# One-hot tables in quads of four tokens in an 8-core diffusion step kernel

## The chip, the cores and the metric

The kernel runs on the 8 cores of one Trainium2 chip. Every core runs the same program on its own inputs: three cores take the prompt, five the latent tokens, and each core finishes 52 tokens of its own. The metric is device time in microseconds of the slowest core; lower is better.

TensorE (PE) multiplies matrices, VectorE (DVE), ScalarE (ACT) and GpSimd (POOL) work element by element, and SyncE's queue (SPq) issues most of the DMAs. For each matmul TensorE first loads a stationary operand of 128 rows by up to 128 columns (a weight load, PEld) and then streams the columns of a moving operand past it.

## The reference, cut to what matters

The model has two layers. Each is a mixer followed by a PEER channel mixer, which retrieves experts by product keys. Only the PEER mixer of layer 0 matters here:

```python
q = (xb @ w_q).reshape(TOKEN_BLOCK, PEER_HEADS, 2, PEER_DKEY // 2)
s = jnp.einsum('thpd,hpnd->thpn', q, sub_keys)          # 128 keys on either side
...
top_s, pos = lax.top_k(cand, PEER_TOPK)                 # 16 experts for each of 8 heads
idx = jnp.take_along_axis(cidx, pos, axis=-1)           # idx = i1 * 128 + i2
g = jax.nn.softmax(top_s, axis=-1)
act = jax.nn.gelu(jnp.einsum('thkd,td->thk', u_tab[idx], xb))
return jnp.einsum('thk,thkd->td', g * act, v_tab[idx])
```

There are 16,384 experts in `u_tab` and `v_tab`, with rows of 1024. A token picks 8 x 16 = 128 of them, so it has 128 triples of a first key number i1, a second key number i2 and a weight g.

## The kernel before

In layer 0 the kernel doesn't gather experts: it multiplies all 16,384 with all 256 tokens. A loop `for n in range(P)` has 128 steps; step n handles the 128 experts whose second key number is n. On TensorE a step has 24 matmuls of 256 columns (eight blocks of the model width, three products of high and low parts each, `products`, L969) for U times x, and 12 matmuls of 512 columns (`v_tile`, L969) that add V times the weighted activations of the step before to four PSUM banks. ACT and POOL, or ACT and DVE, split the table's rows in high and low parts: `us` by ACT (L2210) and DVE (`u_part`, L1724), `vs` by ACT (L2229) and POOL (L517). ACT computes the gelu (L2232), DVE multiplies it by the dense weights `wd` (L1746), ACT and DVE split that product in `gs` (L2234, L1751).

`wd` holds, for each token and each expert, the weight with which the token picked it, zero for nearly all. It is built 16 second key numbers (`SLICE`) at a time, in groups of 8 tokens (`BUILD`), so a slice takes 32 groups (`NG`). For one group:

- DVE's `onehots(g)` writes three bf16 tables, with the 128 picks of a token on the partitions. `ohE` (L1704) is 1 where the slice's number equals i2, `ohA` (L1707) is 1 where one of 128 numbers equals i1, and `ohB` (L1711) is `ohE` times the weight, which is kept as a sum of three bf16 parts. The number table they are compared with, `rep16`, repeats every number 8 times; it is filled once at the start (L1328). In all of them the token is the last, fastest index. So for one token, two neighbouring numbers stand 8 bf16 elements, 16 bytes, apart.
- TensorE's `group(g)` (L951) has 8 matmuls, one for each token: the token's `ohA` is the stationary operand (128 columns), its `ohB` the moving one (3 parts x 16 = 48 columns). DVE's `dense(g)` (L1719) adds the three parts out of PSUM into `wd`.
- The first slice is built ahead of the loop by `first_group(g)` (L960): 24 matmuls a group, one for each token and part, of 16 columns, added up in PSUM; ACT copies the result (L2217).

All other seven slices are built inside the loop, two groups in a step, for steps 0 to 111: 224 groups, 1,792 matmuls. The last 16 steps (112 to 127) build nothing.

The order of the work is written out by hand. In a step TensorE issues the first half of U's matmuls, `group(g)`, the second half, the first half of V's (`v_tile`, t = 0), `group(g + 1)`, and the rest of V's; in odd steps the last part also waits for POOL's `v_lo`, as it then hands the table's ring slot back. DVE's order in a step is `onehots(g + 1)`, `u_part(n + 1)`, `dense(g)`, the product with the gelu, `onehots(g + 2)`, the low part `g_lo`, `dense(g + 1)`. The one-hot tables and the PSUM banks are double buffered: `onehots(g)` waits for `w_ready` of group g - 2, `group(g)` for `onehots` of g and `w_copied` of g - 2. SPq streams the tables, 2 MB for two steps, into a ring of three slots.

Of the kernel before, what the change touches and what calls it, by code (L numbers as in the profile page):

```python
# [22 lines left out]
BF16 = mybir.dt.bfloat16  # L23
F32R = mybir.dt.float32r
ALU = mybir.AluOpType
# [4 lines left out]
P = 128  # L30
# [26 lines left out]

BUILD = 8
NG = T // BUILD
PER_STEP = NG // SLICE  # L60
# [123 lines left out]
def build(nc, io):  # L184
    with ExitStack() as ctx:
        def sb(name, shape, dt=F32):
            return ctx.enter_context(nc.sbuf_tensor(name, shape, dt))
# [15 lines left out]
        mine = sb("mine", [P, TILES, HALO])  # L203
        rep16 = sb("rep16", [P, P * BUILD], BF16)
        ones = sb("ones", [P, P])
# [30 lines left out]
        gs = sb("gs", [P, 2, 2, T], F32R)  # L236
        ohA = sb("ohA", [P, 2, P, BUILD], BF16)
        ohE = sb("ohE", [P, 2, SLICE, BUILD], BF16)
        ohB = sb("ohB", [P, 2, 3, SLICE, BUILD], BF16)
        xs = sb("xs", [P, 2, KD, T], F32R)  # L240
# [328 lines left out]
        def _(pe):  # L569
# [377 lines left out]
            def group(g):  # L947
                pe.wait_ge(s("onehots"), g + 1)
                at_least(pe, "w_copied", g - 1)
                for t in range(BUILD):  # L950
                    ins = mm(psum[:, WBANK[g % 2], 3 * SLICE * t:3 * SLICE * (t + 1)], ohA[:, g % 2, :, t],  # L951
                             ohB[:, g % 2].rearrange("p m n t -> p (m n) t")[:, :, t], start=True, stop=True)
                ins.then_inc(s("w_ready"), 1)

            def first_group(g, back=False):
                pe.wait_ge(s("onehots"), g + 1)
                at_least(pe, "w_copied", g - 1)
                for t in range(BUILD):
                    for m in range(3):
                        ins = mm(psum[:, WBANK[g % 2], SLICE * t:SLICE * (t + 1)], ohA[:, g % 2, :, t],  # L960
                                 ohB[:, g % 2, m, :, t], start=m == 0, stop=m == 2)
                        if back and (t, m) == (0, 0):
                            hand_back(ins)
                ins.then_inc(s("w_ready"), 1)
# [269 lines left out]
        def _(dve):  # L1234
# [79 lines left out]
            for n in range(2):  # L1314
# [11 lines left out]
                if n == 0:  # L1326
                    norm_rows("norm0")
            L(V.tensor_copy(rep16.rearrange("p (n t) -> p n t", t=BUILD), bc(iota[:], BUILD)))  # L1328
            L(V.tensor_scalar(keepb[:], cols[:, COLS["b_in"]:COLS["b_in"] + 24], col("keep"), None, ALU.mult))
# [370 lines left out]
            def onehots(g):  # L1700

                tok, first, par = g % NG * BUILD, g // NG * SLICE * BUILD, g % 2
                at_least(dve, "w_ready", g - 1)
                V.tensor_tensor(ohE[:, par], rep16[:, first:first + SLICE * BUILD].rearrange(  # L1704
                    "p (n t) -> p n t", t=BUILD), sel16[:, 1, tok:tok + BUILD].unsqueeze(1).to_broadcast(
                    [P, SLICE, BUILD]), ALU.is_equal).then_inc(s("onehot_i2"), 1)
                V.tensor_tensor(ohA[:, par], rep16.rearrange("p (n t) -> p n t", t=BUILD),  # L1707
                                sel16[:, 0, tok:tok + BUILD].unsqueeze(1).to_broadcast([P, P, BUILD]), ALU.is_equal)
                dve.wait_ge(s("onehot_i2"), g + 1)
                sh = [P, 3, SLICE, BUILD]  # L1710
                V.tensor_tensor(ohB[:, par], ohE[:, par].unsqueeze(1).to_broadcast(sh),  # L1711
                                sel16[:, 2:5, tok:tok + BUILD].unsqueeze(2).to_broadcast(sh),
                                ALU.mult).then_inc(s("onehots"), 1)

# [823 lines left out]
```

## Time and profile before

| | us |
|---|---|
| median of 3 runs | 2193.69 |
| the runs | 2192.27, 2193.69, 2267.61 |
| the profiled execution | 2198.14 |
| its span, slowest core (core 0) | 2196.3 |
| spans of the eight cores | 2183.5 to 2196.3 |

| engine | busy us | share |
|---|---|---|
| PE | 1990.3 | 91% |
| PEld (weight loads) | 1510.8 | 69% |
| DVE | 1292.2 | 59% |
| ACT | 681.1 | 31% |
| POOL | 625.5 | 28% |

Matmuls are pipelined, so a matmul's listed duration is longer than its share of TensorE's time. What a matmul costs in a run of matmuls is the distance from its start to the start of the next one. The layer-0 expert loop lies from about 777 to 1681 us of the span, and the first slice's build from 729.7 to 776.2 us.

### The profile page before, as it was taken

Reading aid. Unit: us, or ns where it says so; the run is one execution under the profiler, and the core shown is the slowest. Engines: PE = TensorE matmul, PEld = TensorE weight load, DVE = VectorE, ACT = ScalarE, POOL = GpSimd, SP = SyncE. Lnnn points to the kernel's source line nnn. Section 1 sums busy time; section 2 is a strip of 40 time slices with the busy share of each in tenths; the row PEclk is TensorE's granted clock in tenths of the full one; section 3 lists DMA queues with packets and bytes.
Section 4 is the critical chain, followed back from the end, with each engine's and each line's share of the span. In section 5 each row is a group of like instructions: output and inputs, shape, how many; then the busy total and the mean of one; then the engine's idle time right before and its main releaser. Section 6 shows DMA issues by size and latency. Waiting matters only on the chain.

```text
span 2196.3 us, 30870 instructions; the slowest of 8 cores (2183.5 to 2196.3 us)
## 1 busy us (share of the span) xinstructions
PE 1990.3 (91%) x12208; PEld 1510.8 (69%) x12208; DVE 1292.2 (59%) x2955; ACT 681.1 (31%) x1286; POOL 625.5 (28%) x347
## 2 busy tenths in 40 slices
PE   4999889999899899999999999999999887775896
PEld 1824378888492798988889898888997663422332
DVE  3852754554369777676777767677644765254343
ACT  3412422223141143343333334333354521110000
POOL 0500032211060033333333333333342511104562
PEclk8986789998899689999999999999999899696998
DMA  8651100001545223333333333334345340336994
GB/s 272 202 166 39 77 1 2 1 1 34 191 170 226 82 92 140 154 154 148 131 144 154 154 142 132 149 154 154 136 182 199 140 153 0 122 147 208 305 317 170
DMA packets 35793, 304.32 MB, mean 139 GB/s; under 512 B 5869, under 2 KB 6638, under 8 KB 20546
## 3 DMA queue, kind: packets, MB, share of 16 engines
q1 hardware_dynamic: 20018, 244.67, 30.2%
q0 software_dynamic: 15632, 57.66, 8.2%
q8 instruction: 99, 1.62, 0.3%
q14 instruction: 44, 0.36, 0.1%
HBM read 301.75 MB, written 0.57 MB: 138 GB/s over the span
## 4 chain that ended last, share of the span: by engine, by line
PE 74%; DVE 11%; DMA 9%; ACT 3%; issue 2%; POOL 1%; SPq 0%; DVEq 0%; ACTq 0%; POOLq 0%
PE psum L969 33%; PE psum L951 8%; PE psum L802 7%; DMA ring<-in_u_rows,shared 6%; PE psum L581 5%; PE psum L628 3%; DMA ring<-in_stream 2%; PE psum L960 2%; PE psum L636 2%; PE psum L1096 2%; PE psum L1167 1%; DVE arena L1802 1%; PE psum L1224 1%; DVE arena L1348 1%; PE psum L1075 1%
## 5 line engine op out<-in xcount | busy, mean ns | idle before, releaser
L517 POOL TENSOR_TENSOR vs<-ring,vs 128x1024 fp32r<-128x1024 f32 x128 | 324.3, 2533 | 698.8 <-ACT vs L2229 698.8
L969 PE MATMUL psum<-xs,us 128*128 128x256 f32 x3072 | 417.0, 286 | 0.6 <-ACT wd L2217 0.6
L969 PEld LDWEIGHTS psum<-xs,us 128*128 128x128 f32 x3072 | 395.7, 192 | 11.2 <-issue 0.6
L969 PE MATMUL psum<-vs,gs 128*128 128x512 f32 x1536 | 402.8, 399 | 0.6 <-POOL vs L517 0.6
L969 PEld LDWEIGHTS psum<-vs,gs 128*128 128x128 f32 x1536 | 274.4, 190 | 47.0 <-POOL vs L517 0.8
L951 PE MATMUL psum<-ohB,ohA 128*128 128x48 bf16 x1792 | 209.5, 275 | 0.0
L581 PE MATMUL psum<-ring,condT 128*1 128x512 f32 x352 | 173.0, 653 | 21.2 <-DMA ring<-in_stream 20.9
L951 PEld LDWEIGHTS psum<-ohB,ohA 128*128 128x128 bf16 x1792 | 162.7, 150 | 34.6 <-issue 29.5
L1746 DVE TENSOR_TENSOR shared<-shared,wd 128x256 f32<-128x256 f32 x128 | 82.3, 643 | 176.6 <-ACT shared L2232 176.6
L1719 DVE TENSOR_REDUCE wd<-psum 128x128 f32<-128x384 f32 x224 | 124.6, 556 | 97.7 <-PE psum L951 97.7
L1707 DVE TENSOR_TENSOR ohA<-rep,shared 128x1024 bf16<-128x1024 bf16 x256 | 176.3, 688 | 0.0
L2229 ACT ACTIVATE vs<-ring 128x1024 fp32r<-128x1024 f32 x128 | 136.0, 1062 | 129.2 <-PE psum L969 129.2
L1724 DVE TENSOR_TENSOR us<-ring,us 128x1024 fp32r<-128x1024 f32 x128 | 156.8, 1225 | 7.5 <-ACT us L2210 7.5
L2232 ACT ACTIVATE shared<-psum 128x256 f32<-128x256 f32 x128 | 49.0, 383 | 319.6 <-PE psum L969 319.6
L581 PEld LDWEIGHTS psum<-ring,condT 128*1 128x1 f32 x352 | 30.2, 89 | 152.1 <-issue 146.2
L2210 ACT ACTIVATE us<-ring 128x1024 fp32r<-128x1024 f32 x128 | 134.1, 1048 | 0.0
L1915 DVE SCALAR_TENSOR_TENSOR arena<-ring,psum 128x1024 f32<-128x1024 f32 x52 | 63.5, 1222 | 114.8 <-DMA ring<-in_u_rows,shared 114.8
L1224 PE MATMUL psum<-ring,arena 128*52 128x512 f32 x208 | 106.5, 640 | 0.0
L469 POOL TENSOR_TENSOR us<-ring,us 128x1024 fp32r<-128x1024 f32 x24 | 58.0, 2420 | 158.2 <-ACT us L1974 158.2
L802 PE MATMUL psum<-arena 128*128 128x128 f32 (+1 forms) x640 | 91.3, 301 | 12.5 <-DVE arena L1497 10.0
L628 PE MATMUL psum<-xs,us 128*128 128x256 f32 x576 | 78.7, 298 | 20.7 <-DVE xs L1270 19.5
L802 PEld LDWEIGHTS psum<-arena 128*128 128x128 f32 x640 | 86.6, 216 | 13.1 <-DVE arena L1497 5.3
(453 smaller groups left out, 2763.0 us busy)
## 6 DMA issues: line engine op xcount, KB each, us to landing
ring<-in_stream SPq DMA_DIRECT2D x114, 2048.0 KB, 8.4
ring<-in_dft SPq DMA_DIRECT2D x1, 2048.0 KB, 8.1
arena<-in_filter POOLq DMA_DIRECT2D x1, 1216.0 KB, 8.9
x<-in_x SPq DMA_DIRECT2D x1, 1024.0 KB, 21.4
shared<-in_masks SPq DMA_DIRECT2D x1, 1024.0 KB
arena<-in_window POOLq DMA_DIRECT2D x1, 1024.0 KB, 18.9
ring<-in_u_rows,shared POOLq DMA_INDIRECT x52, 14.4
ring<-in_v_rows,shared POOLq DMA_INDIRECT x52, 14.9
```

Source lines behind the costliest of these rows:

```text
L517: nc.gpsimd.tensor_tensor(vs[:, n % 2, 1, :], table(JOB[("uv", 0)], n)[1], vs[:, n % 2, 0, :].bitcast(F32), ALU.subtract).then_inc(s("v_lo ...
L581: ins = mm(b[0:1, :], condT[:, k:k + 1], w[:, k, :], start=k == 0, stop=k == KD - 1)
L628: ins = mm(b[:, 0:T], w[kw][:, k, :], xs[:, kx, k, :], start=k == 0 and c == 0, stop=k == KD - 1 and c == 2)
L802: ins = mm(b[:, m * n:(m + 1) * n], lhsT(m), rhs(m), start=True, stop=True)
L951: ins = mm(psum[:, WBANK[g % 2], 3 * SLICE * t:3 * SLICE * (t + 1)], ohA[:, g % 2, :, t], ohB[:, g % 2].rearrange("p m n t -> p (m n) t")[ ...
L969: ins = mm(out, a[ka], b[kb], start=start and n == 0, stop=stop and n == 2, skip_group_check=True)
L1224: ins = mm(psum[0:MINE, h, :], adiag[:, n * MINE:(n + 1) * MINE], gathered[:, UBUFS + n % VBUFS, 512 * h:512 * h + 512], start=n == 0, sto ...
L1707: V.tensor_tensor(ohA[:, par], rep16.rearrange("p (n t) -> p n t", t=BUILD), sel16[:, 0, tok:tok + BUILD].unsqueeze(1).to_broadcast([P, P, ...
L1719: V.tensor_reduce(wd[:, g // NG % 2, tok:tok + BUILD, :], psum[:, (5, 7)[g % 2], 0:3 * SLICE * BUILD].rearrange("p (t m n) -> p t n m", t= ...
L1724: V.tensor_tensor(us[:, n % 2, 1, :], table(JOB[("uv", 0)], n)[0], us[:, n % 2, 0, :].bitcast(F32), ALU.subtract).then_inc(s("u_lo"), 1)
L2210: A(us[:, n % 2, 0, :], table(j0, n)[0], ACT.Copy).then_inc(s("u_hi"), 1)
L2229: A(vs[:, n % 2, 0, :], table(j0, n)[1], ACT.Copy).then_inc(s("v_hi"), 1)
```

## The change

The tables are laid out in two quads of four tokens in place of one group of eight. For one token, neighbouring numbers then stand 4 bf16 elements, 8 bytes, apart. `rep16` repeats every number 4 times and is read twice, by a broadcast over the quads. `group` and `first_group` take token t from quad t // 4, place t % 4. The number of matmuls, their columns and their order stay. `ohE` and `ohA` are still one operation each. `ohB` is written in two, one for each quad, of 192 elements in place of 384; only the second one tells TensorE. The three parts' slices, `wd` and all waits stay as they are.

```diff
+QUADS, QUAD = 2, 4
-        rep16 = sb("rep16", [P, P * BUILD], BF16)
+        rep16 = sb("rep16", [P, P * QUAD], BF16)
-        ohA = sb("ohA", [P, 2, P, BUILD], BF16)
-        ohE = sb("ohE", [P, 2, SLICE, BUILD], BF16)
-        ohB = sb("ohB", [P, 2, 3, SLICE, BUILD], BF16)
+        ohA = sb("ohA", [P, 2, QUADS, P, QUAD], BF16)
+        ohE = sb("ohE", [P, 2, QUADS, SLICE, QUAD], BF16)
+        ohB = sb("ohB", [P, 2, QUADS, 3, SLICE, QUAD], BF16)
...
                 for t in range(BUILD):
-                    ins = mm(psum[:, WBANK[g % 2], 3 * SLICE * t:3 * SLICE * (t + 1)], ohA[:, g % 2, :, t],
-                             ohB[:, g % 2].rearrange("p m n t -> p (m n) t")[:, :, t], start=True, stop=True)
+                    q, r = t // QUAD, t % QUAD
+                    ins = mm(psum[:, WBANK[g % 2], 3 * SLICE * t:3 * SLICE * (t + 1)], ohA[:, g % 2, q, :, r],
+                             ohB[:, g % 2, q].rearrange("p m n t -> p (m n) t")[:, :, r], start=True, stop=True)
...
-                        ins = mm(psum[:, WBANK[g % 2], SLICE * t:SLICE * (t + 1)], ohA[:, g % 2, :, t],
-                                 ohB[:, g % 2, m, :, t], start=m == 0, stop=m == 2)
+                        ins = mm(psum[:, WBANK[g % 2], SLICE * t:SLICE * (t + 1)], ohA[:, g % 2, q, :, r],
+                                 ohB[:, g % 2, q, m, :, r], start=m == 0, stop=m == 2)
...
-                V.tensor_tensor(ohE[:, par], rep16[:, first:first + SLICE * BUILD].rearrange(
-                    "p (n t) -> p n t", t=BUILD), sel16[:, 1, tok:tok + BUILD].unsqueeze(1).to_broadcast(
-                    [P, SLICE, BUILD]), ALU.is_equal).then_inc(s("onehot_i2"), 1)
-                V.tensor_tensor(ohA[:, par], rep16.rearrange("p (n t) -> p n t", t=BUILD),
-                                sel16[:, 0, tok:tok + BUILD].unsqueeze(1).to_broadcast([P, P, BUILD]), ALU.is_equal)
+                def places(ap, n):
+                    return ap.rearrange("p (n t) -> p n t", t=QUAD).unsqueeze(1).to_broadcast([P, QUADS, n, QUAD])
+
+                def tokens(part, n):
+                    return sel16[:, part, tok:tok + BUILD].rearrange("p (q t) -> p q t", t=QUAD).unsqueeze(
+                        2).to_broadcast([P, QUADS, n, QUAD])
+                V.tensor_tensor(ohE[:, par], places(rep16[:, first:first + SLICE * QUAD], SLICE), tokens(1, SLICE),
+                                ALU.is_equal).then_inc(s("onehot_i2"), 1)
+                V.tensor_tensor(ohA[:, par], places(rep16[:], P), tokens(0, P), ALU.is_equal)
                 dve.wait_ge(s("onehot_i2"), g + 1)
-                sh = [P, 3, SLICE, BUILD]
-                V.tensor_tensor(ohB[:, par], ohE[:, par].unsqueeze(1).to_broadcast(sh),
-                                sel16[:, 2:5, tok:tok + BUILD].unsqueeze(2).to_broadcast(sh),
-                                ALU.mult).then_inc(s("onehots"), 1)
+                sh = [P, 3, SLICE, QUAD]
+                for q in range(QUADS):
+                    ins = V.tensor_tensor(ohB[:, par, q], ohE[:, par, q].unsqueeze(1).to_broadcast(sh),
+                                          sel16[:, 2:5, tok + QUAD * q:tok + QUAD * (q + 1)].unsqueeze(2).to_broadcast(sh),
+                                          ALU.mult)
+                ins.then_inc(s("onehots"), 1)
```

## Rows read from the trace of the kernel before

**Rows 1.** The page: the chain that ended last, and the granted clock in 40 slices.

```profile
PEclk8986789998899689999999999999999899696998
...
PE 74%; DVE 11%; DMA 9%; ACT 3%; issue 2%; POOL 1%; SPq 0%; DVEq 0%; ACTq 0%; POOLq 0%
```

**Rows 2.** Windows: first slice, steps that build, steps that don't; PE, PEld, DVE, ACT, POOL, clock.

```profile
730.00:776.00 46.00, 46.00 (x766) 45.96 (x765) 34.09 (x92) 10.66 (x37) 0.00 (x0) 0.55 0.14 51
...
1180.00:1280.00 100.00, 100.00 (x721) 89.69 (x720) 71.45 (x154) 39.06 (x55) 34.50 (x14) 1.00 0.38 148
...
1587.00:1700.00 113.00, 113.00 (x674) 93.07 (x672) 47.62 (x70) 50.66 (x76) 39.68 (x18) 1.00 0.51 190
```

**Rows 3.** The chain of waits, 1200 to 1216 us: start, us, what.

```profile
1202.48 0.78 PE psum L951 x8
1203.27 2.85 PE psum L969 x18
1206.11 0.78 PE psum L951 x8
```

**Rows 4.** Timeline of PE: start, duration, line, operands, count, in steps with and without groups.

```profile
1202.33 0.94 PE L951 MATMUL psum<-ohB,ohA 128*128 128x48 bf16 x8
1203.00 0.27 PE L951 MATMUL psum<-ohB,ohA 128*128 128x48 bf16 x1
1203.05 0.48 PE L969 MATMUL psum<-vs,gs 128*128 128x512 f32 x1
...
1605.27 3.04 PE L969 MATMUL psum<-xs,us 128*128 128x256 f32 x24
1608.14 2.91 PE L969 MATMUL psum<-vs,gs 128*128 128x512 f32 x12
1610.89 1.36 PE L969 MATMUL psum<-xs,us 128*128 128x256 f32 x10
```

**Rows 5.** Timeline of DVE: gelu products 104 steps apart, and two of the last steps.

```profile
817.65 0.60 DVE L1746 TENSOR_TENSOR shared<-shared,wd 128x256 f32<-128x256 f32 x1 [1.24 <-ACT shared L2232]
...
1570.96 0.61 DVE L1746 TENSOR_TENSOR shared<-shared,wd 128x256 f32<-128x256 f32 x1 [1.24 <-ACT shared L2232]
...
1597.52 0.72 DVE L1746 TENSOR_TENSOR shared<-shared,wd 128x256 f32<-128x256 f32 x1 [2.26 <-ACT shared L2232]
...
1603.14 0.73 DVE L1746 TENSOR_TENSOR shared<-shared,wd 128x256 f32<-128x256 f32 x1 [2.24 <-ACT shared L2232]
```

**Rows 6.** Timeline in the first slice's build, two groups of 24 matmuls.

```profile
750.52 0.28 ACT L2217 ACTIVATE wd<-psum 128x128 f32<-128x128 f32 x1 [1.16 <-PE psum L960]
750.52 0.23 DVE L1704 TENSOR_TENSOR ohE<-rep,shared 128x128 bf16<-128x128 bf16 x1 [0.34 <-PE psum L960]
...
751.96 0.28 ACT L2217 ACTIVATE wd<-psum 128x128 f32<-128x128 f32 x1 [1.16 <-PE psum L960]
```

**Rows 7.** Timeline of DVE in one step (a second onehots at 1203.88 left out).

```profile
1201.55 0.60 DVE L1746 TENSOR_TENSOR shared<-shared,wd 128x256 f32<-128x256 f32 x1 [1.24 <-ACT shared L2232]
1202.08 0.21 DVE L1704 TENSOR_TENSOR ohE<-rep,shared 128x128 bf16<-128x128 bf16 x1
1202.21 0.68 DVE L1707 TENSOR_TENSOR ohA<-rep,shared 128x1024 bf16<-128x1024 bf16 x1
1202.81 0.35 DVE L1711 TENSOR_TENSOR ohB<-ohE,shared 128x384 bf16<-128x384 bf16 x1
1203.08 0.42 DVE L1751 TENSOR_TENSOR gs<-shared,gs 128x256 fp32r<-128x256 f32 x1
...
1204.88 1.22 DVE L1724 TENSOR_TENSOR us<-ring,us 128x1024 fp32r<-128x1024 f32 x1
1207.00 0.56 DVE L1719 TENSOR_REDUCE wd<-psum 128x128 f32<-128x384 f32 x1 [0.89 <-PE psum L951]
1208.80 0.61 DVE L1746 TENSOR_TENSOR shared<-shared,wd 128x256 f32<-128x256 f32 x1 [1.25 <-ACT shared L2232]
```

**Rows 8.** Timeline of ACT, DVE and POOL: the V split, settled and in an early step.

```profile
1204.72 1.06 ACT L2229 ACTIVATE vs<-ring 128x1024 fp32r<-128x1024 f32 x1 [1.16 <-PE psum L969]
1205.86 2.52 POOL L517 TENSOR_TENSOR vs<-ring,vs 128x1024 fp32r<-128x1024 f32 x1 [4.74 <-ACT vs L2229]
...
786.34 3.76 POOL L517 TENSOR_TENSOR vs<-ring,vs 128x1024 fp32r<-128x1024 f32 x1 [4.90 <-ACT vs L2229]
786.63 1.23 DVE L1724 TENSOR_TENSOR us<-ring,us 128x1024 fp32r<-128x1024 f32 x1
...
788.24 2.32 DVE L1746 TENSOR_TENSOR shared<-shared,wd 128x256 f32<-128x256 f32 x1
...
1600.99 2.41 POOL L517 TENSOR_TENSOR vs<-ring,vs 128x1024 fp32r<-128x1024 f32 x1 [3.21 <-ACT vs L2229]
```

More of the change, by code:

```diff
@@ L58 @@
 BUILD = 8
+QUADS, QUAD = 2, 4
+assert QUADS * QUAD == BUILD
 NG = T // BUILD
@@ L958, in first_group @@
                 for t in range(BUILD):
+                    q, r = t // QUAD, t % QUAD
                     for m in range(3):
-                        ins = mm(psum[:, WBANK[g % 2], SLICE * t:SLICE * (t + 1)], ohA[:, g % 2, :, t],
-                                 ohB[:, g % 2, m, :, t], start=m == 0, stop=m == 2)
+                        ins = mm(psum[:, WBANK[g % 2], SLICE * t:SLICE * (t + 1)], ohA[:, g % 2, q, :, r],
+                                 ohB[:, g % 2, q, m, :, r], start=m == 0, stop=m == 2)
                         if back and (t, m) == (0, 0):
@@ L1327, in _ @@
                     norm_rows("norm0")
-            L(V.tensor_copy(rep16.rearrange("p (n t) -> p n t", t=BUILD), bc(iota[:], BUILD)))
+            L(V.tensor_copy(rep16.rearrange("p (n t) -> p n t", t=QUAD), bc(iota[:], QUAD)))
             L(V.tensor_scalar(keepb[:], cols[:, COLS["b_in"]:COLS["b_in"] + 24], col("keep"), None, ALU.mult))
@@ L1700, in onehots @@
             def onehots(g):
-                tok, first, par = g % NG * BUILD, g // NG * SLICE * BUILD, g % 2
+                tok, first, par = g % NG * BUILD, g // NG * SLICE * QUAD, g % 2
                 at_least(dve, "w_ready", g - 1)
-                V.tensor_tensor(ohE[:, par], rep16[:, first:first + SLICE * BUILD].rearrange(
-                    "p (n t) -> p n t", t=BUILD), sel16[:, 1, tok:tok + BUILD].unsqueeze(1).to_broadcast(
-                    [P, SLICE, BUILD]), ALU.is_equal).then_inc(s("onehot_i2"), 1)
-                V.tensor_tensor(ohA[:, par], rep16.rearrange("p (n t) -> p n t", t=BUILD),
-                                sel16[:, 0, tok:tok + BUILD].unsqueeze(1).to_broadcast([P, P, BUILD]), ALU.is_equal)
-                dve.wait_ge(s("onehot_i2"), g + 1)
-                sh = [P, 3, SLICE, BUILD]
-                V.tensor_tensor(ohB[:, par], ohE[:, par].unsqueeze(1).to_broadcast(sh),
-                                sel16[:, 2:5, tok:tok + BUILD].unsqueeze(2).to_broadcast(sh),
-                                ALU.mult).then_inc(s("onehots"), 1)
+                def places(ap, n):
[6 more added lines that the diff above has]
+                V.tensor_tensor(ohA[:, par], places(rep16[:], P), tokens(0, P), ALU.is_equal)
+                dve.wait_ge(s("onehot_i2"), g + 1)
+                sh = [P, 3, SLICE, QUAD]
[4 more added lines that the diff above has]
+                ins.then_inc(s("onehots"), 1)
             def dense(g):
```

## The prediction

> **What bounds the kernel now.** I began with the page's chain of waits and its clock line [rows 1]: TensorE holds 74% of the chain that ended last, and the clock is high in most slices of the expert loop. The windows [rows 2] then separate three stretches. From 1180 to 1280 us, steps that build two groups each, PE is busy all the time at a granted clock of 1.00 (the 2.4 GHz level) and DVE for 71 of 100 us. From 1587 on, steps that build none, PE is still full. From 730 to 776, the first slice, PE is full too, but at 0.55, so nearly all of it runs at the 1.2 GHz level.
>
> So the price of the groups can be read off the steps. The gelu products at 817.65 and 1570.96 us stand 104 steps apart, 753.31 / 104 = 7.243 us a step; without groups a step takes 5.62 [rows 5]. Two groups cost 1.62 us, one 0.81; the chain gives them 0.78 each [rows 3]. That is 0.10 us for a matmul of 48 columns, while one of 256 columns takes (1608.14 - 1605.27) / 24 = 120 ns and one of 512 columns (1610.89 - 1608.14) / 12 = 229 [rows 4]. Small matmuls are dear here, and whatever they lose falls straight out of the step as long as nothing else fills it.
>
> **What a one-hot matmul spends.** From the first to the eighth start of a group it is 0.67 us in seven steps, 96 ns each; the next matmul, of the f32 kind, starts 0.05 after the eighth [rows 4]. I read this as 49 ns or so of streaming, and 47 of loading weights which, in this bf16 form, isn't hidden behind the stream. The two f32 sizes give (229 - 120) / 256 = 0.43 ns a column, one cycle of 2.4 GHz, and 120 - 107 = 13 ns fixed. So the 48 columns take (50 - 13) / 48 = 0.77 ns each, nearly two cycles.
>
> The first slice is a second witness. A group of 24 matmuls of 16 columns takes 1.44 us there [rows 6], 60 ns each at 1.2 GHz. With a cycle a column that leaves 60 - 13 = 47 ns beside the stream. If at 2.4 GHz a column cost 0.43 too, 96 - 21 = 75 ns would be left beside it: loading would be slower at the faster clock, which makes no sense. Leaving 47 there as well, the columns cost (96 - 47) / 48 = 1.02 ns. Both ways the reads of columns 16 bytes apart are paid with 0.77 to 1.02 ns instead of 0.43, and they look limited by the memory's side, as a cycle of 1.2 GHz is 0.83 ns.
>
> **The change, part by part.**
>
> *The moving operand.* At 8 bytes apart two columns lie where one lay. If it is a count of 16-byte pieces that costs 0.83 ns each, the stream is back at one cycle of 0.42 a column: 48 x 0.42 = 20 ns a matmul. The ends are 0 (8 bytes are as bad as 16; nothing in the trace reads at 8) and 48 x (1.02 - 0.43) = 28. I take 20, by the clock argument. 1,792 matmuls x 20 = 36 us.
>
> *The stationary operand.* The same change of distance, for 128 columns in 47 ns. The ends are 0 (the 47 ns are the same at both clocks and may be fixed) and half of it, 23. No row parts reading from the rest, so I take the middle, 12 to 13: 1,792 x 13 = 23 us.
>
> *The first slice.* At the lower clock 0.83 ns a column is what the array takes itself, so I take no gain. DVE would end it soon anyway: it waits 0.34 of 1.44 us [rows 6], so its part of a group is 1.10, and with 0.07 more (below) the 32 groups can't gain more than 0.27 each, 9 us. The ends are 0 and 9.
>
> *DVE's second write.* `ohE`, `ohA` and `ohB` have 128, 1024 and 384 elements and follow each other at 0.13, 0.60 and 0.27 us [rows 7]: 0.52 ns an element and 0.07 fixed. Two writes of 192 elements cost 0.33 in place of 0.27, so 0.07 a group, 0.13 a step. DVE's work in a step is 7.25 - 0.89 - 1.25 = 5.11 us [rows 7]; 5.24 lies well within 6.7. The waits that it has for TensorE, 2.1 us a step, cover it. Its ends are 0 and, if the cover were gone, 112 x 0.13 = 15 us lost. The one semaphore comes with the second write, so TensorE and the operations queued behind it on DVE get everything 0.07 later. The `ohB` that starts at 1202.81 [rows 7] is used by the group at 1206.1 [rows 3], some 3 us on, so that hurts nobody. In the first slice the 0.34 of waiting hides it.
>
> *`rep16`.* One fill, once, of half the size: at most a third of a microsecond. Nothing.
>
> *What comes next in line.* A step becomes 7.243 - 16 x 0.033 = 6.71 us. U and its group are 0.27 shorter, so the gelu's product comes that much earlier after V's end, while POOL's V split is tied to V's end. Now that split ends at 1208.38, the product starts at 1208.80 [rows 7, 8]: 0.42 apart, then 0.15. With DVE's round starting later in the shorter step, its fp32 subtraction at L1724 slides over POOL's operation. An early step shows the price: POOL took 3.76 instead of 2.41 us, and the gelu's product 2.32 instead of 0.61, ending 0.46 after POOL [rows 8]. I expect this to become the settled pattern, with DVE at 5.24 + 1.0 to 1.7 of being held. It still doesn't reach TensorE: ACT starts V's split 0.20 after the step's start, POOL 1.14 later, and ends by 1.34 + 3.76 = 5.10 at worst. The second half of V, which waits for it in odd steps, begins at 24 x 0.12 + 0.54 + 6 x 0.23 + 0.54 = 5.34. A margin of 0.24 us is left of 2.0, so from about 0.12 more saved in each group on, further savings are given back.
>
> **The sum.** 36 + 23 = 59 us off the profiled execution's 2198.1 gives 2139; against the median of the runs shown, 2193.7, which is 4.4 lower, 2135. My forecast is 2135 us.
>
> **The rivals.**
>
> *Half the relief.* Only the stream, or only the weights, gains: 16 to 20 ns or 13 ns a matmul, 2158 to 2170. For it: the 47 ns beside the stream are the same at both clocks, as a fixed cost would be. Against it: both operands are read from tables of the same layout.
>
> *No relief.* Distance isn't what the 96 ns are made of, or 8 bytes are as bad as 16. Then only DVE's hidden write is left: 2194, give or take 4. For it: no operand anywhere in this trace is read at 8 bytes, and my 0.77 and 1.02 come from two places that don't agree well. Against it: without a charge on the columns the two clocks can't be reconciled. The Trainium skill has a rule that says this rival outright (SBUF — State Buffer, Door 1: The DMA port swizzle): one can stride "for free" up to 8 bf16 elements, which is what the kernel before does. The same passage asks for two hits in each 16-byte line, which 8 elements don't give; the rows side with the second sentence.
>
> *DVE takes over, the slower side.* The place is `onehots`: new patterns with a repeated outer dimension and runs of four. If the bf16 operations lose their half rate, they cost what fp32 ones do, (1.22 - 0.42) / 768 = 1.04 ns an element [rows 7], so 0.52 x 1536 = 0.80 a group more, and DVE's step is 5.11 + 2 x 0.87 = 6.85. Alone that only eats the gain. It decides from 7.24 on, when being held by POOL adds over 0.39; the early step shows up to 1.7. With half of that, 0.85, a step is 7.70: 112 x 0.46 = 51 us more, and in the first slice 32 x (1.10 + 0.87 - 1.44) = 17 more, 2262. Against it: the innermost run stays contiguous and even in number in all operands.
>
> **How the numbers follow.** Full relief, 27 to 50 ns a matmul, 2105 to 2145: 0.53. Half: 0.18. None: 0.22. DVE over the line: 0.07. A measurement of this kernel can tell about 2%, 44 us, from no change, so the line is 2150. Faster is the first case and a sliver of the second, 0.55; slower 0.07; the rest, 0.38, within 2%. The range runs over full, half and no relief: 2108 to 2196. It leaves out 0.07 above, and a few hundredths on either side. The forecast case's own range is 2105 to 2145.
>
> **What the changed kernel's profile would show.** Starts within a group about 63 ns apart, where 80 would be half relief and 96 none; the chain's piece for a group at 0.51 instead of 0.78. Steps of 6.71 us, and 5.62 unchanged from step 112 on. The first slice's groups still 1.44 apart. DVE: `ohA` at 0.68 as before, two `ohB` of about 0.25; above 1.2 for `ohA` it is the slower rival. POOL's split at up to 3.7 in the building steps, with the gelu's product held until 0.46 after it, and no wait of PE for POOL. If PE shows such waits, the margin of 0.24 was wrong; if the starts are 63 ns apart but the step isn't shorter, DVE or POOL took the gain.

## The result and the profile after

The changed kernel takes 2139.22 us (median of 10 runs, 2136.49 to 2249.31) against 2195.6 for the kernel before in the same rounds. The ratio is 0.9744, with an interval of 0.9732 to 0.9755: 2.6% faster, 4 us from the forecast of 2135. (In some executions the cores of one die run at a lower granted clock and take longer; the ratios leave these out, the ranges include them.) The profiled execution took 2142.61 us, its slowest core (core 4) has a span of 2140.7. The total agrees much better than its terms do, and most of what follows is about that.

The page first: the shares of the chain by engine, its largest lines, and the costliest groups (instruction, count | busy us, mean ns | idle before it and its releaser).

```profile
PE 51%; DVE 17%; POOL 11%; ACT 9%; DMA 8%; issue 4%; SPq 0%; DVEq 0%; ACTq 0%; POOLq 0%
...
L519 POOL TENSOR_TENSOR vs<-ring,vs 128x1024 fp32r<-128x1024 f32 x128 | 476.9, 3726 | 485.9 <-ACT vs L2240 485.9
...
L1757 DVE TENSOR_TENSOR shared<-shared,wd 128x256 f32<-128x256 f32 x128 | 225.6, 1763 | 75.1 <-ACT shared L2243 75.1
```

Before, PE held 74% of the chain and POOL 1% [rows 1]. Now PE has 51%, and POOL, DVE and ACT have 37% together. POOL's split of V has a mean of 3.73 us where it took 2.41 to 2.52 in the settled steps [rows 8], and the gelu's product on DVE 1.76 us where it took 0.60. So the relieved TensorE isn't the only bound any more. The chain in two neighbouring steps says who took over (start, us, what):

```profile
1202.75 1.51 PE psum L973 x12
...
1204.28 0.39 ACT shared L2243
...
1204.70 1.81 DVE shared L1757
...
1206.86 0.68 ACT us L2221
...
1207.81 1.05 ACT vs L2240
...
1208.93 3.93 POOL vs L519
...
1212.91 1.20 PE psum L973 x4
```

It leaves PE with the end of U, goes through the gelu (ACT), its product (DVE), the high parts of the next tables (ACT) and V's split (POOL), and comes back to PE over 8 us later. The timeline of the same stretch (start, duration, engine and line, operands, count, idle before and its releaser):

```profile
1202.11 3.92 POOL L519 TENSOR_TENSOR vs<-ring,vs 128x1024 fp32r<-128x1024 f32 x1 [2.89 <-ACT vs L2240]
1202.20 0.54 PE L954 MATMUL psum<-ohB,ohA 128*128 128x48 bf16 x8
...
1202.55 1.22 DVE L1735 TENSOR_TENSOR us<-ring,us 128x1024 fp32r<-128x1024 f32 x1
1202.57 1.68 PE L973 MATMUL psum<-xs,us 128*128 128x256 f32 x12
...
1204.28 0.39 ACT L2243 ACTIVATE shared<-psum 128x256 f32<-128x256 f32 x1 [2.25 <-PE psum L973]
1204.70 1.80 DVE L1757 TENSOR_TENSOR shared<-shared,wd 128x256 f32<-128x256 f32 x1 [0.47 <-ACT shared L2243]
...
1206.54 0.42 ACT L2245 ACTIVATE gs<-shared 128x256 fp32r<-128x256 f32 x1 [1.87 <-DVE shared L1757]
...
1207.32 1.58 PE L973 MATMUL psum<-xs,us 128*128 128x256 f32 x12
1207.81 1.04 ACT L2240 ACTIVATE vs<-ring 128x1024 fp32r<-128x1024 f32 x1
1208.93 3.92 POOL L519 TENSOR_TENSOR vs<-ring,vs 128x1024 fp32r<-128x1024 f32 x1 [2.90 <-ACT vs L2240]
1210.83 0.39 ACT L2243 ACTIVATE shared<-psum 128x256 f32<-128x256 f32 x1 [1.97 <-PE psum L973]
...
1212.02 0.54 PE L954 MATMUL psum<-ohB,ohA 128*128 128x48 bf16 x8
1212.91 1.65 PE L973 MATMUL psum<-vs,gs 128*128 128x512 f32 x6 [0.35 <-POOL vs L519]
...
1217.92 0.39 ACT L2243 ACTIVATE shared<-psum 128x256 f32<-128x256 f32 x1 [2.26 <-PE psum L973]
```

Three readings. First, a group of one-hot matmuls occupies PE from 1202.20 to 1202.57, 0.37 us, where it was 0.72 [rows 4]; within a group the starts are 47 ns apart (96 before). Second, the gelu copies at 1204.28, 1210.83 and 1217.92 are 6.55 and 7.09 us apart: steps alternate. Without any wait a step would be 6.535 (the mean in experiment 7, where no step waits); odd ones of 7.04 to 7.11 us bring the mean to 6.807. Third, the extra half microsecond sits in odd steps, where the second half of V waits for POOL's low part. PE could have begun it at 1212.02 + 0.37 = 1212.39 and does so at 1212.91.

The waits from 900 to 1500 us show how often (us in total, times, longest):

```profile
POOL vs L519 <- ACT vs L2240: 254.3, 88, 2.9
ACT gs L2245 <- DVE shared L1757: 176.7, 89, 2.1
PEld psum L973 <- POOL vs L519: 21.7, 45, 0.5
```

88 steps, 45 waits, 0.48 us each: every second step.

Last, the windows of the three stretches (PE, PEld, DVE, ACT, POOL, clock, DMA share and rate), the answers to [rows 2]:

```profile
731.00:766.00 35.00, 30.06 (x728) 27.38 (x728) 34.91 (x125) 11.34 (x38) 0.00 (x0) 0.54 0.18 60
1000.00:1400.00 400.00, 390.38 (x3060) 342.20 (x3059) 380.13 (x767) 159.70 (x236) 229.51 (x60) 1.00 0.41 157
1530.00:1620.00 90.00, 90.00 (x569) 81.72 (x568) 36.36 (x47) 42.16 (x61) 37.50 (x16) 1.00 0.48 183
```

In the first slice DVE is now the full engine (34.91 of 35) and PE isn't, at the same granted clock of 0.54. In the building steps DVE is busy or held for 95%, where it had 71 of 100 us. The steps that build nothing are as before.

**Where the time went.** Comparing core 0 of both profiles: the building steps went from 808.6 to 760.7 us, 47.9 less (47.1 to 48.0 on the eight cores); from the first slice's start to the first gelu 53.2 became 40.9, 12.3 less; from the gelu of step 112 to that of step 127 it is 84.3 in both. That is 60.2 us. The span of the slowest core is some 56 shorter, 2140.7 (core 4) for 2196.3 (core 0). The rest lies in work that the change doesn't touch: the stretch after the loop is 3 to 12 us longer on most cores and 3.6 shorter on one, the one ahead of the loop between 3.6 longer and 21 shorter. I have no cause for these.

### The profile page after: what moved, and what is told of

Read it like the earlier page. It is cut to its first block, busy times and chain, and to the rows that moved or that the text cites. A ratio compares the mean times of both kernels' runs of the same rounds, so it can differ in the third digit from the quotient of the medians.

```text
span 2140.7 us, 31126 instructions; the slowest of 8 cores (2111.5 to 2140.7 us)
## 1 busy us (share of the span) xinstructions
PE 1907.1 (89%) x12208; PEld 1413.7 (66%) x12208; DVE 1441.6 (67%) x3211; ACT 669.6 (31%) x1286; POOL 778.3 (36%) x347
## 4 chain that ended last, share of the span: by engine, by line
PE 51%; DVE 17%; POOL 11%; ACT 9%; DMA 8%; issue 4%; SPq 0%; DVEq 0%; ACTq 0%; POOLq 0%
PE psum L973 16%; POOL vs L519 10%; PE psum L804 7%; PE psum L583 6%; DMA ring<-in_u_rows,shared 6%; DVE shared L1757 5%; PE psum L630 3%; ACT vs L2240 3%; DMA ring<-in_stream 2%; PE psum L638 2%; ACT us L2221 2%; PE psum L1100 2%; PE psum L1228 1%; PE psum L1171 1%; ACT shared L2243 1%
## 5 line engine op out<-in xcount | busy, mean ns | idle before, releaser
L519 POOL TENSOR_TENSOR vs<-ring,vs 128x1024 fp32r<-128x1024 f32 x128 | 476.9, 3726 | 485.9 <-ACT vs L2240 485.9
L973 PE MATMUL psum<-xs,us 128*128 128x256 f32 x3072 | 416.0, 286 | 0.6 <-ACT wd L2228 0.6
L1757 DVE TENSOR_TENSOR shared<-shared,wd 128x256 f32<-128x256 f32 x128 | 225.6, 1763 | 75.1 <-ACT shared L2243 75.1
L2245 ACT ACTIVATE gs<-shared 128x256 fp32r<-128x256 f32 x128 | 53.7, 420 | 234.9 <-DVE shared L1757 234.9
L954 PE MATMUL psum<-ohB,ohA 128*128 128x48 bf16 x1792 | 122.0, 222 | 0.3 <-DVE ohB L1721 0.3
L954 PEld LDWEIGHTS psum<-ohB,ohA 128*128 128x128 bf16 x1792 | 88.7, 119 | 34.9 <-issue 29.5
L1721 DVE TENSOR_TENSOR ohB<-ohE,shared 128x192 bf16<-128x192 bf16 x512 | 107.0, 249 | 0.0
L558 POOL DMA_INDIRECT ring<-in_u_rows,shared x52 | 49.3, 948 | 150.2 <-DVE shared L1916 99.9
```

The source lines that it names most:

```text
L519: nc.gpsimd.tensor_tensor(vs[:, n % 2, 1, :], table(JOB[("uv", 0)], n)[1], vs[:, n % 2, 0, :].bitcast(F32), ALU.subtract).then_inc(s("v_lo ...
L973: ins = mm(out, a[ka], b[kb], start=start and n == 0, stop=stop and n == 2, skip_group_check=True)
L1757: V.tensor_tensor(gw[:, n % 2, :], gel[:, n % 2, :], wd[:, n // SLICE % 2, :, n % SLICE], ALU.mult).then_inc(s("g_made"), 1)
```

## The experiments

**1. DVE's order.** After the first reading I held the place of `u_part` in DVE's queue responsible: it is the fp32 subtraction that overlaps POOL. Here it comes ahead of the one-hot tables, so that it ends before POOL begins.

```diff
-                if build:
-                    onehots(g + 1)
                 if n + 1 < P:
                     u_part(n + 1)
+                if build:
+                    onehots(g + 1)
```

> The changed kernel with one thing more: in the loop DVE does u_part(n + 1), the fp32 subtraction, ahead of onehots(g + 1) and not behind it, so that it is over when POOL's V split begins. Theory (the hold is a loop: DVE's gelu product is held by POOL's V split, ACT's g_hi and u_hi queued ahead of v_hi come late, POOL starts late, and PE waits for POOL in odd steps): POOL's operation goes from 3.73 us back to 2.4 to 2.5, the gelu product from 1.8 to 2.1 down to 0.6, PE's waits for POOL vanish, the alternation of steps of 6.54 and 7.08 ends at 6.50 to 6.54, and the time is 0.27 to 0.31 x 112 = 30 to 34 us below the changed kernel's: 2105 to 2110. Rival (odd steps are long for another reason: the ring slot's hand-back or TensorE's own reads): steps still alternate and the time stays at 2139.

Measured: the profiled execution took 2145.86 us, against 2142.61 for the change as it is; its 5 runs go from 2145.86 to 2281.17 and allow no ratio. The steps still alternate, 6.53 and mostly 7.03 to 7.11, some up to 7.55; their mean is 6.81 to 6.85 on the eight cores, 6.81 in the changed kernel. Nothing was gained. The timeline (core 0) shows why:

```profile
1206.36 1.21 DVE L1735 TENSOR_TENSOR us<-ring,us 128x1024 fp32r<-128x1024 f32 x1
...
1206.98 3.92 POOL L519 TENSOR_TENSOR vs<-ring,vs 128x1024 fp32r<-128x1024 f32 x1 [2.89 <-ACT vs L2240]
...
1208.23 0.41 DVE L1721 TENSOR_TENSOR ohB<-ohE,shared 128x192 bf16<-128x192 bf16 x2
...
1209.29 2.07 DVE L1757 TENSOR_TENSOR shared<-shared,wd 128x256 f32<-128x256 f32 x1 [0.19 <-ACT shared L2243]
```

The fp32 subtraction is out of the way, and the bf16 writes of the tables hold POOL just as long. POOL ends at 1210.90, 2.26 us after the last `ohB` (1208.64). In the changed kernel it ends at 1206.03, 2.26 after `u_part` (1203.77); before the change at 1208.38, 2.27 after `u_part` (1206.11) [rows 7, 8]. So POOL does its work of 2.3 us only when DVE's whole run of back-to-back operations on SBUF has ended, whichever they are. (With fewer columns for POOL, in experiments 7 and 10, it ends 1.15 and 0.6 us after that run, in 80 of 80 steps on core 0.) Then DVE's next one, the product, waits in turn: it ends at 1211.36, 0.46 after POOL. The Trainium skill (SBUF — State Buffer, Terms) has it that DVE and GpSimd share a port pair by an exclusive lock, and that "the loser **fully blocks**". By that rule every overlap is a sum, and the trace agrees in both directions, with 3.92 us in place of 2.4 on POOL and 2.07 in place of 0.60 on DVE. My theory that the place of this one operation counts fell. What fits is the sum, which experiments 6 to 10 put to the test. From start to start, DVE's SBUF operations of a step are 0.53 for the product, two times 1.07 for the tables, 0.33 for `g_lo` and 1.14 for `u_part`, 4.1 us; with POOL's 2.4 that is 6.5, the length of PE's own step. In the kernel before it was 6.4, against steps of 7.24.

**2. The same order in the kernel before**, as a base for the next two.

> The kernel before, with the same swap of u_part and onehots alone. Theory (PE is the only bound of its steps of 7.243 us, POOL's split ends 0.4 us before the gelu product starts): no change, ratio 0.998 to 1.002, steps 7.24. Rival (DVE's order costs the kernel before something too): some microseconds faster, steps below 7.2.

Measured: 2200.63 against 2199.41, ratio 1.001 (0.9982 to 1.0037), steps of 7.243 us. The order costs nothing there, so what experiments 3 and 4 show comes from the layout: in neither does PE wait for POOL or DVE between 900 and 1500 us.

**3. Only the stationary operand in quads.** On top of experiment 2, `ohA` as in the change, `ohE` and `ohB` as before:

```diff
-        ohA = sb("ohA", [P, 2, P, BUILD], BF16)
+        ohA = sb("ohA", [P, 2, QUADS, P, QUAD], BF16)
```

> The kernel before with the swap, and only the stationary table ohA laid out in quads; ohE and ohB stay in groups of eight, with one write of ohB. Theory (stream and weight load follow each other and both pay for 16-byte distances): starts within a group 70 to 75 ns apart instead of 93, steps of 6.85 to 6.95 us, time 35 to 42 us below before. Rival A (only the moving operand's distance costs): 93 ns, no gain. Rival B (the weights carry all of it): 47 ns, steps of 6.50.

**4. Only the moving operand in quads**, on top of experiment 2, with the two writes of `ohB`:

```diff
-        ohE = sb("ohE", [P, 2, SLICE, BUILD], BF16)
-        ohB = sb("ohB", [P, 2, 3, SLICE, BUILD], BF16)
+        ohE = sb("ohE", [P, 2, QUADS, SLICE, QUAD], BF16)
+        ohB = sb("ohB", [P, 2, QUADS, 3, SLICE, QUAD], BF16)
```

> The kernel before with the swap, and only ohE and ohB in quads (two writes of ohB); the stationary table ohA stays in groups of eight. Theory (both pay): 65 to 75 ns apart, steps of 6.8 to 6.95 us, 35 to 50 us below before; together with the stationary table alone the two savings add up to the 46 ns of the changed kernel. Rival A (only the moving operand counts): 47 ns, steps of 6.50. Rival B (only the weights): 93 ns, no gain.

Measured: the stationary operand alone gives a ratio of 0.9887 (0.9851 to 0.9924), the moving one alone 0.9848 (0.9794 to 0.9902), both 0.9744. The first is within 2% of no change; the second isn't told apart from that by its two runs, 2171.91 and 2156.05 us. The steps say more: 7.142 us on all eight cores with the stationary operand alone, 6.853 to 6.881 with the moving one. (Of the first one's 25 us, 11 are from the loop and 13 from the first slice.) First a group and its successor with only the stationary operand changed:

```profile
1201.48 0.89 PE L952 MATMUL psum<-ohB,ohA 128*128 128x48 bf16 x8
1202.15 1.68 PE L970 MATMUL psum<-xs,us 128*128 128x256 f32 x12
```

and with only the moving one:

```profile
1205.36 0.67 PE L952 MATMUL psum<-ohB,ohA 128*128 128x48 bf16 x8
1205.88 1.68 PE L970 MATMUL psum<-xs,us 128*128 128x256 f32 x12
```

The groups take 0.67 and 0.52 us, where they take 0.72 before and 0.37 with both. The distances of starts are 90, 63, 96 and 47 ns. In the first slice, at the 1.2 GHz level and with 16 columns, it is the other way round: the stationary operand alone brings 33 ns in place of 60, the moving one alone nothing (60 to 61). The loads of a group there with the stationary operand changed, 24 in 0.88 us with the duration of the last one, and 70 loads with only the moving one changed, in 4.31 us (core 3):

```profile
738.32 0.88 PEld L961 LDWEIGHTS psum<-ohB,ohA 128*128 128x128 bf16 x24 [0.29 <-DVE ohB L1719]
...
739.85 4.31 PEld L961 LDWEIGHTS psum<-ohB,ohA 128*128 128x128 bf16 x70
```

In the loop the savings are 6 and 33 ns alone and 49 together. If the load of weights and the stream followed each other, the single savings would add up to the joint one. They don't. It looks like the longer of two things that run beside each other:

| | weights, 128 columns | stream, 48 columns | pace |
|---|---|---|---|
| before (16 and 16 bytes) | 60 | 90 | 96 |
| stationary only (8, 16) | 33 or less | 90 | 90 |
| moving only (16, 8) | 60 | 47 | 63 |
| both (8, 8) | 33 or less | 47 | 47 |

The 60 ns of weights are the same at both levels of the clock: the first slice of the kernel before begins at the 2.4 GHz level, and its matmuls of 16 columns stand 60 ns apart there too. The 33 is from the first slice. The stream at 16 bytes costs 90 / 48 = 1.9 ns a column, at 8 bytes 0.98. The 96 of before is a little more than its stream alone. This table is fitted to the four kernels, so it had to be tried on other distances (experiments 8, 10 and 11).

**5. DVE's second write alone**, in the kernel before: `ohB` in two operations of half the numbers each.

```diff
+                for q in range(2):
+                    half = slice(SLICE // 2 * q, SLICE // 2 * (q + 1))
+                    ins = V.tensor_tensor(ohB[:, par, :, half], ohE[:, par, half].unsqueeze(1).to_broadcast(sh),
```

> The kernel before, with nothing changed but that ohB is written in two operations of 192 elements (the halves of the 16 numbers, all 8 tokens). The layout in groups of eight stays. Theory (PE is the bound, DVE's extra 0.07 us a group lies under its waits): steps stay 7.243, ratio 0.998 to 1.002. Rival (every start of an operation on DVE costs on the path): up to 15 us slower, ratio 1.007.

Measured: 2203.48 against 2201.3, ratio 1.0017 (0.9971 to 1.0063), steps of 7.243 us. Nothing, while PE is the bound.

**6. POOL's time taken away.** From step 4 on POOL computes only 256 of V's 1024 low-part columns; the others are left out.

```diff
-                nc.gpsimd.tensor_tensor(vs[:, n % 2, 1, :], table(JOB[("uv", 0)], n)[1],
-                                        vs[:, n % 2, 0, :].bitcast(F32), ALU.subtract).then_inc(s("v_lo"), 1)
+                w = D if n < 4 else 256
+                nc.gpsimd.tensor_tensor(vs[:, n % 2, 1, 0:w], table(JOB[("uv", 0)], n)[1][:, 0:w],
+                                        vs[:, n % 2, 0, 0:w].bitcast(F32), ALU.subtract).then_inc(s("v_lo"), 1)
```

> The changed kernel, with POOL's V split cut to 256 of 1024 columns from step 4 on (the other columns of V's low part are left out, stale values stay in them). Theory (DVE and POOL exclude one another: a step's DVE operations on SBUF, about 4.1 us, and POOL's 2.4 add up to 6.5 to 6.8, and that is what a step of the changed kernel lasts): with POOL at about 0.7 the sum is 4.9, PE is the bound alone, steps are 6.50 to 6.54 without alternation, 30 to 34 us below the changed kernel, 2105 to 2110. Rival (odd steps are long for TensorE's own sake or for the ring): 6.54 and 7.08 still alternate.

Measured: 2122.02 us (2 runs), ratio 0.9658 (0.9577 to 0.9738). The timeline:

```profile
1201.51 0.38 ACT L2244 ACTIVATE shared<-psum 128x256 f32<-128x256 f32 x1 [2.26 <-PE psum L974]
1201.93 0.61 DVE L1758 TENSOR_TENSOR shared<-shared,wd 128x256 f32<-128x256 f32 x1 [1.29 <-ACT shared L2244]
...
1205.86 1.36 POOL L520 TENSOR_TENSOR vs<-ring,vs 128x256 fp32r<-128x256 f32 x1 [5.19 <-ACT vs L2241]
...
1208.04 0.38 ACT L2244 ACTIVATE shared<-psum 128x256 f32<-128x256 f32 x1 [2.25 <-PE psum L974]
```

The steps are 6.53 us, none waits, and the product takes 0.61 again. (The exception is cores 2 and 3 of the profiled execution, of 2133.55 us, where the granted clock is 0.81 from some 1300 us on and 30 steps are longer. The other run took 2110.48, as expected.) So the 0.27 us a step that the changed kernel gives back come and go with POOL's split.

**7. The same relief with all the work done.** Of V's low part DVE takes the upper 512 columns, as a second fp32 operation right behind `dense(g)`; POOL keeps the lower ones, and TensorE waits for both.

```diff
+            def v_part(n):
+                dve.wait_ge(s("v_hi"), n + 1)
+                V.tensor_tensor(vs[:, n % 2, 1, 512:D], table(JOB[("uv", 0)], n)[1][:, 512:D],
+                                vs[:, n % 2, 0, 512:D].bitcast(F32), ALU.subtract).then_inc(s("v_lo2"), 1)
```

> The changed kernel with the whole computation, but DVE takes columns 512 to 1023 of V's low part (a subtraction of 512 columns behind dense(g)), POOL columns 0 to 511. DVE does 1024 columns in 1.22 us, POOL in 2.41. Theory (exclusion of DVE and POOL): DVE's 4.1 + 0.6 and POOL's 1.25 are 6.0, below PE's 6.50; steps 6.50 to 6.60, PE's waits for POOL gone, time 2105 to 2115. Rival (DVE's own load is what counts, not the exclusion): DVE gets 0.6 us more a step, 5.9 and the held product, so steps are as long as now or longer, 2139 or more.

Measured: 2108.69 us (2105.67 to 2113.38), ratio 0.9592 (0.9561 to 0.9624), 30.5 us below the change; 112 x (6.807 - 6.535) = 30.5. (The two medians are from different rounds; the difference of the ratios makes it 33.) The timeline:

```profile
1201.96 1.91 POOL L519 TENSOR_TENSOR vs<-ring,vs 128x512 fp32r<-128x512 f32 x1 [4.64 <-ACT vs L2248]
...
1203.19 1.23 DVE L1730 TENSOR_TENSOR vs<-ring,vs 128x512 fp32r<-128x512 f32 x1
1204.15 0.38 ACT L2251 ACTIVATE shared<-psum 128x256 f32<-128x256 f32 x1 [2.26 <-PE psum L973]
1204.56 0.61 DVE L1765 TENSOR_TENSOR shared<-shared,wd 128x256 f32<-128x256 f32 x1
...
1210.67 0.39 ACT L2251 ACTIVATE shared<-psum 128x256 f32<-128x256 f32 x1 [2.25 <-PE psum L973]
```

The two engines still collide: DVE's half takes 1.23 us, waiting for POOL. But all of it ends by 1204.42, ahead of the gelu's product, which starts right when its input is there. The steps are 6.52 to 6.54 us.

**8. Pairs of two tokens**, 4 bytes apart, on top of that: `QUADS, QUAD = 4, 2`, with `ohB` in four writes.

> The kernel of the run before with the one-hot tables in four pairs of two tokens: neighbouring numbers are 4 bytes apart and ohB is written in four operations of 96. From the runs so far a stream of 48 columns and a weight load of 128 columns overlap, and each is charged by pieces of 16 bytes: 90 and 60 ns at 16 bytes apart, 47 and 33 at 8. Theory (a charge per piece, until a column costs its own cycle): at 4 bytes the stream needs 48 x 0.43 to 24, the weights 15 to 20; starts are 25 to 33 ns apart and PE's step is 6.50 - 16 x 0.016 = 6.2 to 6.3. DVE pays 0.13 more a group. If the exclusion leaves room, steps of 6.3 to 6.4 and 2080 to 2095. Rival (8 bytes already give full speed, 47 ns is a floor of another kind): 47 ns stay, steps of 6.5 or, with DVE's extra writes, 6.6, 2105 to 2120.

Measured: 2113.43 us, ratio 0.9616 (0.9588 to 0.9644), no better than experiment 7. The starts are 25 ns apart, so TensorE did gain. But steps alternate again, 6.25 and 6.90, mean 6.577:

```profile
1200.02 1.63 PE L973 MATMUL psum<-vs,gs 128*128 128x512 f32 x6 [0.51 <-DVE vs L1730]
```

Now V's second half waits for DVE's piece of the split, which stands behind two more `ohB` writes. Again a relief of TensorE that DVE and POOL give back.

**9. Pairs with less for DVE and POOL.** The parts of `ohB` become its outer index, so three writes do; DVE takes 640 columns of V's low part, POOL 384.

```diff
-        ohB = sb("ohB", [P, 2, QUADS, 3, SLICE, QUAD], BF16)
+        ohB = sb("ohB", [P, 2, 3, QUADS, SLICE, QUAD], BF16)
...
+                for m in range(3):
+                    ins = V.tensor_tensor(ohB[:, par, m], ohE[:, par], tokens(2 + m, SLICE), ALU.mult)
```

> Whole computation: tables in four pairs of two tokens (4 bytes apart), ohB laid out part by part and written in three operations of 128 elements instead of four of 96, and DVE takes 640 of the 1024 columns of V's low part, POOL 384. PE's step with matmuls 25 ns apart is 6.25 us (seen in the even steps of the run before). Theory (DVE's operations on SBUF and POOL's split exclude one another, the sum decides): DVE 5.0 - 0.13 + 0.13 and POOL 0.95 give 5.95, below 6.25; steps 6.25 to 6.45, 2075 to 2098. Rival (DVE's place in the order decides, the V part sits too late behind u_part): steps still alternate near 6.25 and 6.9, 2110 or more.

Measured: 2084.68 us against 2195.28, ratio 0.9496 (0.9476 to 0.9517); steps of 6.25 and 6.34. In every second step the second half of V still begins 0.1 us late.

**10. The same with 768 and 256 columns.**

> As the run before it, but DVE takes 768 columns of V's low part and POOL 256. Theory: the exclusive sum is 5.0 - 0.13 + 0.27 + 0.65 = 5.8, DVE alone 6.1 with its PSUM reads; steps 6.25 to 6.4, 2072 to 2095. Rival (DVE's own load, not the exclusion, is the bound by now): slower than the run before by up to 0.13 us a step, 15 us.

Measured: 2077.35 us (2072.94 to 2164.14), ratio 0.9456 (0.9433 to 0.9479). This kernel beats both: 5.4% below the kernel before and some 62 us below the change. All steps take 6.25 us and PE never waits (core 3):

```profile
1203.95 0.37 PE L954 MATMUL psum<-ohB,ohA 128*128 128x48 bf16 x8
1204.17 1.68 PE L973 MATMUL psum<-xs,us 128*128 128x256 f32 x12
...
1205.89 0.39 ACT L2248 ACTIVATE shared<-psum 128x256 f32<-128x256 f32 x1 [2.11 <-PE psum L973]
1206.31 0.60 DVE L1762 TENSOR_TENSOR shared<-shared,wd 128x256 f32<-128x256 f32 x1
...
1212.14 0.38 ACT L2248 ACTIVATE shared<-psum 128x256 f32<-128x256 f32 x1 [2.11 <-PE psum L973]
```

A group takes 0.22 us here, 25 ns a matmul. The halving of the distance has paid twice: 96 to 47 ns, and 47 to 25. But the 25 aren't the stream of 48 columns. The first slice begins at a granted clock of 1.00 here, and its matmuls, of 16 columns, stand 25 ns apart as well (core 3, two groups):

```profile
727.64 1.36 PE L964 MATMUL psum<-ohB,ohA 128*128 128x16 bf16 x48
```

Something else sets the pace at 4 bytes, the load of the weights or a floor that every matmul has; no run parts the two. The stream's own price there is 0.5 ns a column at most.

**11. The other way: 32 bytes.** In the kernel before, `ohA` and `ohB` get room for 16 tokens and use 8, so that neighbouring numbers are 32 bytes apart.

```diff
+        ohA = sb("ohAw", [P, 2, P, 2 * BUILD], BF16)[:, :, :, 0:BUILD]
+        ohB = sb("ohBw", [P, 2, 3, SLICE, 2 * BUILD], BF16)[:, :, :, :, 0:BUILD]
```

> The kernel before with ohA and ohB in groups of 16 places of which 8 are used, so that neighbouring numbers stand 32 bytes apart; ohE, the number of writes and all counts as before. Theory (the charge is one per 16-byte piece that a column opens): 32 bytes open no more pieces than 16, starts within a group stay 91 to 96 ns apart and 60 in the first slice, steps 7.24, no change. Rival (the charge grows with the distance): 150 to 180 ns, steps above 8 us, more than 90 us slower.

Measured (one run): 2202.18 us against 2195.28, steps of 7.273 us against 7.243.

```profile
1204.31 0.96 PE L953 MATMUL psum<-ohBw,ohAw 128*128 128x48 bf16 x8
1205.06 1.67 PE L971 MATMUL psum<-xs,us 128*128 128x256 f32 x12
```

The starts are 97 ns apart for 96, the groups take 0.75 for 0.72. Twice the distance costs next to nothing more, half of it saves half. So the charge doesn't go by the distance as such. A charge for each 16-byte piece that is opened fits 32, 16 and 8 bytes (one a column at 32 and 16, one for two columns at 8); at 4 bytes, where it would be one for four, something else is longer.

## Why the prediction came out as it did

**The cause was right.** The distance of the columns was what made these matmuls dear. "No relief" and "half the relief" fell, as the starts are 47 ns apart, where they asked for 96 and 80. "DVE takes over" fell in the form it was given, as `ohA` takes 0.68 us as before. The rule quoted for "no relief" (the Trainium skill, SBUF — State Buffer, Door 1: The DMA port swizzle), a stride of up to 8 bf16 "for free", is contradicted by 96, 47 and 25 ns at 8, 4 and 2 elements. The two hits in a 16-byte line, which the same passage asks for, aren't enough for the full rate either: the quads have them and cost twice what the pairs do.

**The reading of a matmul's 96 ns as 49 + 47 in series: wrong.** This is the first step that failed. It rested on a start, that of the f32 matmul 0.05 after the eighth one-hot matmul, taken as the end of streaming. The four layouts fit two things beside each other, of which the longer sets the pace: a stream of 90 and a load of 60. The longer of these two is 90, not quite the 96 measured; what the other 6 are stays open. The first slice, used as second witness, had the right number (60 ns) with the wrong content: the load of weights set the pace there.

**The relief: right in kind, too small in size.** I took 20 + 13 = 33 ns a matmul. The steps give (7.243 - 6.535) / 16 = 44 ns where PE is the bound. Alone, the stationary operand is worth (7.243 - 7.142) / 16 = 6 in the loop, where I had 13, and the moving one (7.243 - 6.853) / 16 = 24, where I had 20; only together do they give 44. The end of 50 that I had for full relief held it.

**The first slice: missed.** Put at 0 with ends of 0 and 9, it gave 12.3 us. I had argued that at 1.2 GHz the array is the limit. The load of weights was, at 60 ns. It fell to 33 (group 1.08 and 1.14 us), and then DVE is the bound, as foreseen. The end of 9 was too low because DVE's part of a group came out at some 1.11 and not at 1.17; 32 x (1.44 - 1.11) are 10.6 of the 12.3, and I haven't traced the rest. The timeline of ACT's copies of the first slice, one a group, in the changed kernel:

```profile
740.12 0.28 ACT L2228 ACTIVATE wd<-psum 128x128 f32<-128x128 f32 x1 [0.80 <-PE psum L964]
...
741.26 0.28 ACT L2228 ACTIVATE wd<-psum 128x128 f32<-128x128 f32 x1 [0.87 <-PE psum L964]
```

**DVE's second write: right.** Two writes take 0.41 in the timeline for 0.35, and alone they cost nothing while TensorE is the bound (experiment 5). In the changed kernel they add 0.13 to a sum of DVE and POOL that has reached TensorE's step; what that costs, no run shows. `rep16` shows nowhere.

**"It still doesn't reach TensorE": wrong.** This is the second step that failed, and it took 30.5 us back. POOL's slide under DVE's round and the hold of the product until 0.46 after POOL came as forecast. The working then let ACT start V's split 0.20 us after the step's start, always. It does in even steps (1200.99 for 1200.77). But the held product makes ACT wait 1.9 to 2.1 us with `g_hi`, and behind that in ACT's queue stand the next `u_hi` and `v_hi`. In odd steps ACT then starts late, here at 1207.81, 0.49 after the step's start at 1207.32; POOL ends at 1212.86, 5.54 after it, for my 5.10; and the second half of V is due at 5.07, for my 5.34. A margin of 0.24 became a wait of half a microsecond: 0.29 from ACT's queue, 0.16 from POOL's 3.92 for 3.76, and 0.27 from the larger relief. I had asked what waits for the product on DVE and TensorE, and not what stands behind it on ACT. The warning that further savings would be given back from there on was to the point, only the line lay lower.

**The sum.** 59 us were forecast and 56 came. In the loop 59 were expected; the full relief would be 112 x 0.708 = 79, of which 30.5 went back and 48 stayed; the first slice's 12 came unforeseen. Two misses of one sign and one of the other cancelled, which is luck; the 4 us between forecast and median say nothing for the steps.

## What to carry to other kernels

A matmul with few columns cost about the longer of its two reads here, so find out which one it is by changing each alone; for bf16 operands read with a stride, pack the index that TensorE walks as densely as the writer allows, down to 4 bytes here. Before trusting a gain on the bounding engine, add up what VectorE and GpSimd do on SBUF in one period, as if they were one engine: once that sum nears the period, shift columns between the two rather than shorten TensorE further. By the counts given with the experiments, the sums 6.5 of the change, 6.2 of experiment 8 (4.7 + 0.26 + 1.25) and 5.95 of experiment 9 brought waits of 0.5, 0.65 and 0.1 us in every second step, where TensorE's own steps are 6.53, 6.25 and 6.25 us; 6.0 under 6.53 (experiment 7) and 5.8 under 6.25 (experiment 10) brought none. The place in the queue isn't ruled out as a part of it: in experiment 8 the wait was for the operation at the end of DVE's round. And for every instruction that will be held, look at what is queued behind it on the engine that waits for it, not only at who reads its result.

## What the runs showed of the hardware

- Strided bf16 reads of TensorE, as a moving operand of 48 columns, cost 1.9 ns a column at 16 bytes, about the same at 32, 0.98 at 8 and 0.5 or less at 4. As a stationary operand, 128 columns at 16 bytes took 60 ns at the 1.2 and at the 2.4 GHz level alike, 33 or less at 8 bytes, 25 or less at 4. At 4 bytes matmuls of 16 and of 48 columns stood 25 ns apart alike, at the 2.4 GHz level.
- Per matmul, (step - 5.620) / 16 is 101 ns before, 95 with the stationary operand changed, 77 with the moving one, 57 with both, 40 with pairs. These are 5 to 15 ns above the distance of starts in a group: 0.04 to 0.12 us a group go at its borders, in every layout.
- A run of bf16 operations of DVE keeps POOL off SBUF just as an fp32 one does. POOL's recorded duration includes that wait: 3.92 us for work of 2.4. DVE's reduce out of PSUM wasn't held: it takes 0.55 us inside POOL's operation as outside of it.
